# Output projection of an even decoder layer begun ahead of a block boundary

### Which function is being tuned?

```python
o_a = o_a * lax.rsqrt(jnp.mean(o_a * o_a, axis=-1, keepdims=True) + EPS) * hg_g.astype(F32)
o_a = o_a.reshape(B, T, HG_V) * jax.nn.silu(g_a.astype(F32))
...
o_b = stick_breaking(q_b, k_all, v_all, sb_bias, q_start).reshape(B, T, SB_W)
out = jnp.concatenate([o_a.astype(h.dtype), o_b.astype(h.dtype)], axis=-1) @ w_out
...
x = x + g1 * rms_norm(m, norm_g[l, 1])
h = rms_norm(x, norm_g[l, 2]) * (1 + sc2) + sh2
x = x + g2 * rms_norm(mlp(h, mlp_w1[l], mlp_w2[l]), norm_g[l, 3])
```

### Which lines change?

For output tiles 0 to 3 the products with input tiles 0 to 5 are issued at the end of the first block, into PSUM banks 0 to 3; the second block adds the products with input tiles 6 and 7 to them. Output tiles 4 to 7 are computed whole in the second block, as before. The copies of the sample's attention into tiles 4 to 7 are put ahead of the normalisation of the HGRN2 heads on VectorE, and a new semaphore, `s_mixed`, says when each part is there. The chunk `("ada", 1, 7)` is loaded in the first block, and the fourth weight buffer is used from `("ada", 1, 8)` on.

```diff
--- before.py
+++ after.py
@@ -296,6 +296,9 @@
 ADA_TRUNK = (range(7, 10), range(10, 12))
 
 
+OUT_LATE, OUT_STARTS = (6, 7), (0, 0, 4, 4)
+
+
 def weight_of(job):
 
     t, _ = job
@@ -397,7 +400,7 @@
         s_A0, s_df, s_e, s_x, s_pm, s_A, s_oi, s_Oi, s_o, s_O, s_sq, s_ss, s_ln, s_rt = (sem(n) for n in (
             "pairs_zeroed", "diff", "level_exp", "scaled", "pairs_mm", "kept", "inner_mm", "inner_out", "inter_mm", "o_out",
             "squares_out", "sumsq", "log_out", "rstd_out"))
-        s_Sn = sem("state_out")
+        s_Sn, s_mixed = sem("state_out"), sem("mixed_heads_out")
         s_z, s_zb, s_aa, s_ae, s_al, s_sp, s_m, s_acc, s_w, s_wm, s_om, s_b, s_kept = (sem(f"at_{n}") for n in (
             "z_mm", "z_out", "abs_out", "exp_out", "soft_out", "softplus_out", "softplus_masked", "exponent_mm",
             "w_out", "w_masked", "o_mm", "early_tiles_free", "o_kept"))
@@ -497,7 +500,7 @@
             sp.dma_start(core.outs["k"], core.KT[:, :, SEQ - CH:NT]).then_inc(core.s_stored, 16)
             sp.dma_start(core.outs["v_p"], core.VT[:, NCH - 1, :]).then_inc(core.s_stored, 16)
             sp.dma_start(core.outs["v_s"], core.VTS[0:TQ, :]).then_inc(core.s_stored, 16)
-            core.stream.load(sp, ("even_out", 1))
+            core.stream.load(sp, ("ada", 1, 7))
             sp.wait_ge(s_Sn, 2)
             sp.dma_start(core.outs["hgrn_p"], S[:, 1]).then_inc(core.s_stored, 16)
             sp.wait_ge(core.s_stored, 16 * 5)
@@ -812,6 +815,18 @@
                 job(n, weights_for(n), range(KT // 2 * part, KT // 2 * (part + 1)))
                 if part and last_job[weight_of(JOBS[n])] == n:
                     core.stream.finish(weight_of(JOBS[n]))
+
+            def out_products(units, some):
+
+                pe.wait_ge(s_w, STEPS - 1)
+                pe.wait_ge(s_kept, 1)
+                w = core.stream.take(pe, ("even_out", 0))
+                for u in units:
+                    for k in some:
+                        pe.wait_ge(s_mixed, 1 if u > 1 and k > 3 else 2)
+                        m = pe.matmul(PS[:, u, 0:W], w[:, k * HALF + u * P:k * HALF + (u + 1) * P], core.M[:, k, :],
+                                      start=(k == OUT_STARTS[u]), stop=False)
+                        core.stream.release(m)
 
             beside = {f_step[i]: ("f", i) for i in range(NPRE)}
             beside.update({i_step[i]: ("i", i) for i in range(NPRE)})
@@ -853,6 +868,9 @@
                 if m == 14:
                     output_sums()
             outputs(STEPS - 1)
+            out_products((2, 3), (4, 5))
+            out_products((2, 3, 0, 1), (0, 1, 2, 3))
+            out_products((0, 1), (4, 5))
 
 
         @block.scalar
@@ -1376,17 +1394,19 @@
                                               O[:, h0:h1, 0:PW], ALU.add)
                     q.then_inc(s_O, 1)
                 if m == 14:
+                    dve.wait_ge(s_oT, 1)
+                    for b in range(2):
+                        r = SBD * b
+                        turned = PS[r:r + SBD, ring_bank["sample", 0], 2 * P:3 * P].rearrange("p (i c) -> p i c", c=QUAD)
+                        q = dve.tensor_copy(core.M[r:r + SBD, 4:KT, PW:W], turned[:, :, TQ * b:TQ * (b + 1)])
+                    q.then_inc(s_mixed, 1)
                     dve.wait_ge(s_rt, 1)
                     mine.step(dve.tensor_tensor(O, O, rs, ALU.mult))
                     mine.wait()
                     for h in range(HGH):
-                        dve.scalar_tensor_tensor(out=core.M[:, h, :], in0=O[:, h, :], scalar=vec(core, "hgrn_g", h, h + 1),
-                                                 in1=G[:, h, :], op0=ALU.mult, op1=ALU.mult)
-                    dve.wait_ge(s_oT, 1)
-                    for b in range(2):
-                        r = SBD * b
-                        turned = PS[r:r + SBD, ring_bank["sample", 0], 2 * P:3 * P].rearrange("p (i c) -> p i c", c=QUAD)
-                        dve.tensor_copy(core.M[r:r + SBD, 4:KT, PW:W], turned[:, :, TQ * b:TQ * (b + 1)])
+                        q = dve.scalar_tensor_tensor(out=core.M[:, h, :], in0=O[:, h, :], scalar=vec(core, "hgrn_g", h, h + 1),
+                                                     in1=G[:, h, :], op0=ALU.mult, op1=ALU.mult)
+                    q.then_inc(s_mixed, 1)
 
             scores(0)
             scores(1)
@@ -1534,6 +1554,8 @@
                 src = M if t == "out" else HN
                 pairs = [(w[:, k * HALF + (u % 4) * P:k * HALF + (u % 4 + 1) * P], src[:, k, :]) for k in range(KT)]
             for k, (a, b) in enumerate(pairs):
+                if not last and n < BANKS and k not in OUT_LATE:
+                    continue
                 if last and t == "out":
                     if n in FIRST and k < HT:
                         continue
@@ -1986,7 +2008,7 @@
         core = Core()
         core.ins, core.outs = ins, outs
         sb = lambda n, s, d=F32: top.enter_context(nc.sbuf_tensor(n, s, d))
-        core.stream = Stream(nc, top, weight_uses(ins), ("ada", 1, 7))
+        core.stream = Stream(nc, top, weight_uses(ins), ("ada", 1, 8))
         core.s_stored = nc.alloc_semaphore(name="outputs_stored")
         core.PS = top.enter_context(nc.psum_tensor("PS", [P, 8, HALF], F32))
         core.const = sb("const", [P, NKEPT])
```

### Where does the old version spend its time?

How to read it: one execution, slowest core, us unless ns; L and a number is a source line. 1 busy time by engine, 2 the same in 40 slices (tenths; PEclk the granted TensorE clock), 3 DMA queues, 4 the chain that set the end, 5 groups by cost and what they waited for, 6 DMA issues and landing times. The chain is left out here.

```text
span 825.4 us, 11095 instructions; the slowest of 8 cores (815.2 to 825.4 us)
## 1 busy us (share of the span) xinstructions
PE 766.9 (93%) x4652; PEld 577.9 (70%) x4652; DVE 278.7 (34%) x665; ACT 219.1 (27%) x494; POOL 31.8 (4%) x46
## 2 busy tenths in 40 slices
PE   3489999998999999999987999999998989999996
PEld 2076556673434944445555989999997988999995
DVE  2157602340000056346656441110115977111001
ACT  3046310110001354255444332210003235111111
POOL 0000000000003000300000000000000340000000
PEclk9679999999999999999998999999999999999998
DMA  8999466528465820301100999665666288999740
GB/s 250 324 310 329 156 252 218 204 102 238 185 262 199 264 103 0 102 1 52 50 1 13 321 291 323 241 256 218 218 252 238 110 128 280 313 333 348 278 167 28
DMA packets 19346, 164.23 MB, mean 199 GB/s; under 512 B 5592, under 2 KB 7384, under 8 KB 9952
## 3 DMA queue, kind: packets, MB, share of 16 engines
q1 hardware_dynamic: 17008, 158.88, 56.8%
q0 software_dynamic: 1280, 4.20, 1.8%
q10 hardware_dynamic: 1008, 0.44, 0.3%
HBM read 161.69 MB, written 1.82 MB: 198 GB/s over the span
## 5 line engine op out<-in xcount | busy, mean ns | idle before, releaser
L571 PE MATMUL PS<-weights,even_h_old 128*128 128x512 f32 x288 | 130.9, 600 | 1.1 <-ACT even_i_old L1023 0.7
L1543 PE MATMUL PS<-trunks_h,weights 128*128 128x166 f32 (+1 forms) x752 | 100.1, 293 | 0.0
L1543 PE MATMUL PS<-trunks_hidden,weights 128*128 128x166 f32 (+1 forms) x768 | 99.7, 291 | 0.0
L1543 PEld LDWEIGHTS PS<-trunks_hidden,weights 128*128 128x128 f32 x768 | 99.1, 190 | 0.0
L1543 PEld LDWEIGHTS PS<-trunks_h,weights 128*128 128x128 f32 x752 | 98.7, 190 | 0.0
L571 PEld LDWEIGHTS PS<-weights,even_h_old 128*128 128x128 f32 x288 | 52.9, 190 | 64.8 <-issue 61.3
L238 PE MATMUL PS<-weights,c_silu 128*24 128x512 f32 x352 | 46.9, 655 | 15.2 <-DMA weights<-in_ada 15.1
L573 PE MATMUL PS<-even_h_new,weights 128*128 128x166 f32 (+1 forms) x320 | 59.0, 345 | 2.1 <-ACT even_h_new L886 2.1
L573 PEld LDWEIGHTS PS<-even_h_new,weights 128*128 128x128 f32 x320 | 52.2, 194 | 10.3 <-issue 5.6
L1705 DVE TENSOR_TENSOR trunks_hidden<-trunks_hidden 128x166 f32<-128x166 f32 (+1 forms) x64 | 20.0, 316 | 105.9 <-ACT trunks_hidden L1607 105.9
L1601 ACT ACTIVATE trunks_terms<-PS 128x166 f32<-128x166 f32 (+1 forms) x32 | 9.6, 299 | 139.2 <-PE PS L1543 138.5
(11 more groups left out here) (297 smaller groups left out, 875.9 us busy)
## 6 DMA issues: line engine op xcount, KB each, us to landing
weights<-in_w SPq DMA_DIRECT2D x24, 2048.0 KB, 9.6
weights<-in_ada SPq DMA_DIRECT2D x22, 2048.0 KB, 9.8
weights<-in_even_in SPq DMA_DIRECT2D x9, 2048.0 KB, 10.9
trunks_weights_more<-in_w SPq DMA_DIRECT2D x8, 2048.0 KB, 10.3
weights<-in_even_out SPq DMA_DIRECT2D x2, 2048.0 KB, 8.3
trunks_weights_more<-in_ada SPq DMA_DIRECT2D x2, 2048.0 KB, 14.1
weights<-in_odd_in SPq DMA_DIRECT2D x2, 2048.0 KB, 9.3
weights<-in_odd_out SPq DMA_DIRECT2D x2, 2048.0 KB, 10.3
```

The source lines that it names most:

```text
L571: m = pe.matmul(bank, a(k), w[:, k * HALF:(k + 1) * HALF], start=(k == 0), stop=(k == KT - 1))
L1543: m = pe.matmul(PS[:, n % BANKS, 0:N], a, b, start=(k == 0), stop=(k == len(pairs) - 1))
```

### How long did it take before?

| | |
|---|---|
| median of 3 runs | 828.08 us (827.33 to 961.81) |
| profiled execution | 827.22 us |
| its span, slowest core (8 cores) | 825.4 us (815.2 to 825.4) |
| TensorE (PE) busy | 766.9 us, 93% of the span |
| VectorE (DVE) busy | 278.7 us, 34% |
| ScalarE (ACT) busy | 219.1 us, 27% |
| HBM traffic | 198 GB/s over the span |

### What was predicted before the run?

At the barrier TensorE was taken to wait on VectorE's tail, then run at a lowered clock: 828.1 - 1.8 (tail) - 0.8 (clock) = 825.5 us, range 823.0 to 828.0.

### Faster or slower?

Run time stayed within half a per cent, up by 0.44%.

The changed kernel takes 830.75 us as the median of 9 runs, the kernel before 827.33 us on the same chip: ratio 1.0044 with a 95% interval of 1.0028 to 1.0061. It is 3.6 us slower, where 825.5 us had been forecast, and it lies above the range of 823.0 to 828.0. Ratios here compare undisturbed runs alone, so a median over all runs need not be the one before times the ratio.

A forecast was written before the change was run, and what follows sets the result against it.

The forecast's parts named there:

- TensorE then ends the block at about 454.8: End of first block: with 6.7 us of moved matmuls TensorE finishes last, and the barrier's 1.57 us follow.
- The tail of 1.8 us: Before the barrier: TensorE's wait for VectorE's last copy, 1.8 us of the 3.40 us gap, is hidden by moved products.
- The shorter gap gives back 0.8 us of clock: Projection behind the barrier: a 1.6 us gap saves about half of the 1.5 us lost to the half clock level.
- The moved products bring nothing by themselves: At the barrier: no product is removed and the barrier is not hidden; only the 1.8 us of tail are.
- Late MLP weights: After the projection: first MLP weights, issued near 459, land near 473.5, about when the norm is done; may cost some tenths.
- The strongest way to the other side: After the norm: the first MLP weights' load lands 4 us late, all cores wait for weights, time 829.5 us.

### Why was the prediction wrong?

**The main cause.** The change made the kernel 0.44% slower because the 256 KB store of the HGRN2 state was issued behind the 2 MB adaLN load that the change had moved ahead of the barrier. The load had to wait for a buffer that came free only at the end of the attention. The first block may end only when the store has landed, so SyncE waited 8.3 us for it (core 5) and was the last engine at the barrier. With these two issues swapped and nothing else, the ratio to the kernel before fell from 1.0044 to 0.9997, and to 0.9973 in a second comparison; the gap at the barrier fell from 4.3 to 5.4 us on the eight cores to 1.53 us on all of them. With the load alone moved, in the kernel before, and no product, the mean gap rose from 3.1 to 10.9 us and the time to 835.74 us.

Point by point:

- *"TensorE then ends the block at about 454.8 instead of VectorE at 449.9, and the barrier's 1.57 us follow."* This step failed. It took for granted that the last of two engines ends the block, and left SyncE out: the gap was 4.79 us on the mean of eight cores instead of 1.57. The prediction saw that one weight load moves ahead of the barrier and asked only what that does to later loads; it did not ask what stands behind that load in SyncE's program, a store and the wait for it. In the profile before, the store went out at 430.73 us on core 5, 16 us before the barrier ended, and so carried no weight; the diff alone shows that it must move behind the release of a buffer at the end of the attention.
- *The tail of 1.8 us, in which TensorE waited for VectorE's last copy, is filled.* The mechanism was right and hidden by the first fault. With the store ahead of the load the gap was 1.53 us instead of a mean of 3.09, a gain of 1.56 us on average and 1.87 on a core that had 3.40.
- *The shorter gap gives back 0.8 us of clock.* In the changed kernel the clock took instead: behind the gap of 4.45 us the granted clock of core 5 was 0.56 for 3.3 us, and the projection's matmuls took 21.30 us on average against 20.15 before. With the store ahead of the load they took 18.82, so the clock gave back 1.33 us there. Both kernels ran the moved products at 1.00 just before the gap; 1.53 us of gap kept it and 4.3 to 5.4 us lost it. The 0.8 was sized on one core alone: before the change two of the eight had lost nothing (18.32 us for the 128 records), and two came into the gap at 0.50 already.
- *The moved products bring nothing by themselves.* No gain by number was seen, with the store ahead of the load: 12 products ahead of the barrier gave a stage of 20.13 us, 24 gave 20.18, and in the later comparison the ratios to the kernel before were 0.9977 and 0.9973. The intervals leave room for 1 us.
- *Late MLP weights "may cost some tenths".* In the changed kernel they cost nothing: the wait ahead of the first product with those weights was 0.77 us on all eight cores. Where the projection does end 3 us sooner, with the store ahead of the load, the term was too small. From the end of the projection to that first product 8.38 us passed instead of 6.87, and its first 64 records then took 10.40 us on average instead of 9.26, as on four cores the granted clock was 0.50 to 0.61 behind the wait; in a second profile these were 7.29 and 9.68. That is most of why that kernel won less than the 3.0 us of its stage. The forecast, 825.5 of 828.1 us, is a ratio of 0.997; its two comparisons gave 0.9997 and 0.9973.
- *The strongest way to the other side* was named as late weights, 829.5 us. The side was right, the reason was not: on core 5 no wait for weights stands in the profile there. That its figure lies near the measured 830.75 us is luck.

Of the 3.6 us, 2.8 are accounted for on the average core: 1.7 us of idle time and 1.15 us at the lower clock. Less 0.4 us that the norm gave back, 2.4 us remain. The kernel's time is that of its slowest core, and there the sum is another: from core 1 of the profile before to core 5 of the profile after, 3.3 us apart, the attention ended 0.6 us later, the stage took 1.6 us more, and the part from the first product with the MLP weights to the end 1.1 us more. That part differs by as much between the cores of either kernel (347.4 to 348.6 us in both), and its mean did not change; why was not looked into.

### What carries over to other kernels?

When a change inserts a load into a queue that has waits of its own, read the whole program of that queue up to the next barrier: whatever is issued behind the load now starts after the load's buffer is free and lands after its bytes. List every engine that a barrier waits for, SyncE and its stores among them, and say for each when it arrives; SyncE was early by 12 us in the profile before and became the last by one load put ahead of its store. Work moved to the front of a barrier paid here for the idle time that it filled and for the clock that a shorter gap kept, and it shortened the time that loads issued behind the barrier have. A wait that comes of that can cost more than its own length, as the matmuls behind it may run at the lower clock: behind waits of 3.4 and 3.7 us on two cores, 64 records took 12.1 and 12.3 us instead of 9.26.

### What did the runs show of the hardware?

- A small store behind a large load on one queue took about the load's time. In the kernel before, SyncE waited 1.7 us for the 256 KB store alone (core 5); behind a 2 MB load it waited 8.3 us in the changed kernel and 8.4 us with the load alone moved, where the loads themselves took 8.8 and 8.6 us to land. The Trainium skill, page "DMA: Bandwidth & Descriptors", section "Queues, rings and completion order", states that each DMA engine takes the descriptors of one issuer's ring in their order. By that rule the store waits for the load's part on every engine that carries both, and this case's trace agrees; the runs do not tell it from two transfers that share the bandwidth.
- A gap of 1.53 us behind the moved products left the clock alone. In five profiles with that gap, on all 40 cores, the matmuls behind it ran at full speed (80 records in 11.54 us, 104 in 14.93). In the kernel before, two cores kept the full clock through a gap of 2.96 us (128 records in 18.32 us), four lost it within or behind one of 3.40 us (19.99 to 21.24 us), and two with a gap of 2.60 us were at 0.50 before it began (21.02 and 21.14 us). So the length of the gap alone does not say what the clock will do; a wait of 2.00 us ahead of the first product with the MLP weights was followed by 0.57 on one core, and one of 2.66 us on another by 1.00 (both with the store put ahead of the load). A gap of 10.9 us cost no more than those of the kernel before: 20.31 us on average against 20.15. The Trainium skill, page "TensorE: Matmul & The Clock Gate", section "What's actually happening", calls the throttled state the default, which activity releases; the 0.50 granted here behind gaps is its lower level of 1.2 GHz, and the trace agrees.
